# Breaks in a TensorE weight stream: nine 64-column products and one drain in place of twelve 40 x 40 products

## The chip, the cores and the metric

The kernel runs on one core of one Trainium2 chip. The metric is the device time of one execution in microseconds (us). The kernel before was timed in three runs: 1138.95, 1139.14 and 1139.16 us, median 1139.14 us. One further execution was taken by the hardware profiler; all rows below are from it.

## What is computed

Two transformer-like blocks are applied to x of 256 positions by 1024 channels, all in float32. Cut to what matters here:

```python
# first block
h = rmsnorm(x, norm_mix_g)
bg, cg, xv, q, k, v, z, a, b, ga, gb = split(h @ w_in)
y_a = short_conv_branch(bg, cg, xv, conv_a_w) @ w_a_out
y_b = gdn_branch(q, k, v, z, a, b, ...) @ w_b_out      # gated delta rule, chunks of 64
x = x + (sigmoid(ga) * y_a + sigmoid(gb) * y_b) @ w_o
x = x + conv_ffn(rmsnorm(x, norm_ffn_g), w_up, ffn_conv_w, w_down)
x = rmsnorm(x, norm_final_g)
# second block
qa, ka, va, qr, kr, vr, gr, gate_a, gate_b = split(rmsnorm(x, norm1_g) @ w_in_2)
y = sigmoid(gate_a) * (attention(qa, ka, va) @ w_proj_a) + sigmoid(gate_b) * (retention(qr, kr, vr, gr) @ w_proj_b)
x = x + y @ w_out
x = x + square(relu(rmsnorm(x, norm2_g) @ w_up)) @ w_down
```

Nearly all the work is products of the 256 positions with weight matrices, which are each used once.

## The kernel before

All weights are cut into 177 blocks of 1 MB, each of 16 tiles of 128 x 128. `plan()` writes their order `SEQ` out by hand: n is the number of a block, and (kind, j) its name, as ("u1", 3). Every engine walks the same order. For block n, SyncE loads it into one of four slots of `raw` (`load(n)`, once block n-4 has been used), ScalarE rounds it to the high part `wh` (L980), VectorE subtracts to get the low part `wl` (L1343), and TensorE multiplies. Each tile takes three products of type fp32r (a single-pass form of float32), high by high, high by low, and low by high, with a weight tile or an activation tile as the stationary operand and 256 moving columns. These are the lines L540 (blocks 0 to 2), L597 (kinds va and vr) and L609 (all others). So a block is 48 products in a row, each with a weight load of its own, and the last of them adds one to the semaphore `mm`.

What else TensorE has to do (norm sums, delta rule, attention, retention) are steps that `schedule()` hangs on a block; `stream(n)` puts the steps of `TODO[n-1]` between the products of block n. Among them: the sum for a norm (L625, in blocks 1, 49, 82 and 146), the head sums (L664: eight products with one moving column, and L683 and L684), the row broadcasts of the delta rule (L714 to L716, fp32r with 256, 128 and 128 moving columns), and the retention (L932, L942). Long runs of blocks have no step: blocks 36 to 48 (z, gb, wb, wo), 52 to 81 (u1, d1), 131 to 145 and 149 to 176.

Before the first product of a block, `stream(n)` waits for the low part (`wl`), for the PSUM buffer that VectorE must have emptied (`ev`), and then, if n is in the table `PAUSE`, calls `pause(n)`. In the kernel before `pause` is one small product: 40 x 40, plain float32, from the identity matrix into the PSUM tile `psA[4]`, whose result nobody reads. The table names twelve blocks: 36, 41, 42, 50, 52, 95, 115, 117, 129, 131, 147 and 149. The tile `onesr`, which the change uses, is a 128 x 128 tile of ones in fp32r, written once at the start for L683 and L684.

Of the kernel before, what the change touches and what calls it, by code (L numbers as in the profile page):

```python
# [247 lines left out]

TODO = schedule()

PAUSE = {n: "short" for n in (36, 41, 42, 50, 52, 95, 115, 117, 129, 131, 147, 149)}

LASTS = (AT[("wo", 3)], AT[("d1", 10)], AT[("w2", 3)])
AHEAD = {n + 1 for n in LASTS}
# [34 lines left out]
def program(nc, wts, par_d, x_d, abw_d, sums_d, mask_d, md_d, dr_d, out_d):  # L289
    with ExitStack() as ctx:  # L290
        def sb(name, shape, dt=F32, own=None):
            return (own or ctx).enter_context(nc.sbuf_tensor(name, shape, dt))

        sem = {name: ctx.enter_context(nc.semaphore("s_" + name)) for name in SEMS}
# [13 lines left out]
        onesr = sb("onesr", [P, P], F32R)  # L308
# [96 lines left out]
        psA = [psP[i // 2][:, i % 2] for i in range(6)]  # L405
# [14 lines left out]
        ident = par[:, PAR["ident"]:PAR["ident"] + P]  # L420
# [70 lines left out]
        def _(pe):  # L491
# [51 lines left out]

            def pause(n):

                pe.matmul(psA[4][:, 0, 0:40], ident[0:40, :], ident[0:40, 0:40], start=True, stop=True)

            def stream(n):

# [24 lines left out]
                if n < 3:  # L574
                    mm = begin(n, prs, ring(key), dict(zip(at, beside)))
                    mm.then_inc(sem["mm"], 1)
                    return
                if n in PAUSE:
                    pause(n)
# [1404 lines left out]
```

## Time and profile before

| | before |
|---|---|
| median of 3 runs | 1139.14 us |
| profiled execution, its own time | 1140.72 us |
| span from first to last instruction in it | 1138.8 us |
| TensorE products busy | 1127.7 us, 99% of the span |
| VectorE, ScalarE, GpSimd busy | 66%, 52%, 14% |
| DMA | 192 MB, mean 169 GB/s |
| granted TensorE clock | 1.00 over the span |

Products overlap each other in the records: one is shown from its start until its result is out, some 0.28 us, while the next starts after 0.11 to 0.12 us. So the pace of the stream is read from the starts of products, or from how many start in a stretch, and not from the length of one. In a count over a window, about 2.4 products reach over its edge and are taken off. "PEld" is the weight load that belongs to a product; the plain float32 product of the pause shows as two of each.

### The profile page before, as it was taken

The page shows a single profiled execution, that of the slowest core. Times are in us where ns is not written, and L with a number is a line of the kernel's source. Part 1 is how long each engine was busy: PE and PEld are TensorE (multiplying, and loading weights), DVE is VectorE, ACT ScalarE, POOL GpSimd, SP SyncE. Part 2 cuts the span into 40 slices and gives each one's busy share as a digit, 9 for nine tenths or more (in the row PEclk, how much of TensorE's full clock was granted, in tenths as well). Part 3 has the DMA queues.
Part 4 walks back from the last instruction along what each step waited for, and adds up shares of the span by engine and source line. Part 5 has one row for each costly group of instructions (what it writes and reads, how often), then busy time and mean ns, then how long its engine had stood idle before and what let it go on. Part 6 is the DMA issues. An engine that isn't in the chain of part 4 may idle for free.

```text
span 1138.8 us, 23332 instructions
## 1 busy us (share of the span) xinstructions
PE 1127.7 (99%) x10334; PEld 1104.8 (97%) x10334; DVE 746.8 (66%) x853; ACT 589.2 (52%) x698; POOL 163.8 (14%) x108
## 2 busy tenths in 40 slices
PE   9999999999999999999899999999999999999998
PEld 7999999999999999999899999999889999999998
DVE  7888765253566997786779667654666557666453
ACT  7676442423755764564665434424797446434341
POOL 0002532000232100000446100000011012301010
PEclk9999999999999999999999999999999999999999
DMA  8445423243465555555555444345444555555552
GB/s 308 136 153 177 151 86 109 75 148 112 148 222 189 182 190 203 200 186 189 181 181 184 163 172 149 123 162 169 176 142 156 185 191 201 176 204 193 185 191 106
DMA packets 27603, 192.29 MB, mean 169 GB/s; under 512 B 3056, under 2 KB 3184, under 8 KB 4848
## 3 DMA queue, kind: packets, MB, share of 16 engines
q1 hardware_dynamic: 27504, 190.82, 48.7%
q8 instruction: 81, 1.33, 0.4%
q14 instruction: 18, 0.15, 0.0%
HBM read 189.76 MB, written 1.05 MB: 168 GB/s over the span
## 4 chain that ended last, share of the span: by engine, by line
PE 45%; ACT 4%; DVE 1%; issue 1%; ACTq 0%
PE psS L609 24%; PE psP L609 11%; PE psS L597 7%; ACT wh L980 1%; ACT t L1290 1%; PE psP L906 1%; PE psP L883 1%; DVE wl L1343 0%; ACT L964 0%; ACT L1073 0%; PE psP L894 0%; ACT L1061 0%; PE psP L917 0%; PE psP L683 0%; PE psP L684 0%
## 5 line engine op out<-in xcount | busy, mean ns | idle before, releaser
L1343 DVE TENSOR_TENSOR wl<-raw,wh 128x2048 fp32r<-128x2048 f32 (+1 forms) x178 | 418.6, 2354 | 132.1 <-ACT wh L980 130.9
L980 ACT ACTIVATE wh<-raw 128x2048 fp32r<-128x2048 f32 x176 | 336.9, 1915 | 252.6 <-DMA raw<-in_wts 246.5
L609 PE MATMUL psS<-Yh,wh 128*128 128x256 f32 x1056 | 300.5, 285 | 1.9 <-issue 1.7
L609 PE MATMUL psS<-Yl,wh 128*128 128x256 f32 x1056 | 292.8, 277 | 0.0
L609 PE MATMUL psS<-Yh,wl 128*128 128x256 f32 x1056 | 292.8, 277 | 0.0
L609 PE MATMUL psS<-Xh,wh 128*128 128x256 f32 x848 | 240.1, 283 | 0.0
L609 PE MATMUL psS<-Xl,wh 128*128 128x256 f32 x848 | 236.0, 278 | 0.0
L609 PE MATMUL psS<-Xh,wl 128*128 128x256 f32 x848 | 236.0, 278 | 0.0
L609 PEld LDWEIGHTS psS<-Yh,wh 128*128 128x128 f32 x1056 | 198.8, 188 | 5.2 <-issue 3.8
L609 PEld LDWEIGHTS psS<-Yl,wh 128*128 128x128 f32 x1056 | 198.7, 188 | 2.5 <-issue 1.9
L609 PEld LDWEIGHTS psS<-Yh,wl 128*128 128x128 f32 x1056 | 198.4, 188 | 0.0
L609 PEld LDWEIGHTS psS<-Xh,wh 128*128 128x128 f32 x848 | 159.9, 189 | 1.8 <-issue 0.5
L609 PEld LDWEIGHTS psS<-Xl,wh 128*128 128x128 f32 x848 | 159.8, 188 | 0.0
L609 PEld LDWEIGHTS psS<-Xh,wl 128*128 128x128 f32 x848 | 159.5, 188 | 0.0
L1349 DVE SCALAR_TENSOR_TENSOR acc<-y,par,acc 128x254 f32<-128x254 f32 (+1 forms) x176 | 73.3, 481 | 8.1 <-ACT acc L1028 8.1
L1343 DVE TENSOR_TENSOR y<-psS,rb 128x512 f32<-128x512 f32 x62 | 42.7, 688 | 52.6 <-PE psS L609 48.6
L597 PE MATMUL psS<-wh,Yh 128*128 128x256 f32 x224 | 63.5, 284 | 0.0
L597 PE MATMUL psS<-wh,Yl 128*128 128x256 f32 x224 | 62.4, 278 | 0.0
L597 PE MATMUL psS<-wl,Yh 128*128 128x256 f32 x224 | 62.3, 278 | 0.0
L1773 POOL TENSOR_TENSOR t<-t,mix 128x512 f32<-128x512 f32 x12 | 15.7, 1306 | 289.2 <-ACT t L1290 224.5
L609 PE MATMUL psP<-Zh,wh 128*128 128x256 f32 x192 | 53.0, 276 | 0.0
L609 PE MATMUL psP<-Zl,wh 128*128 128x256 f32 x192 | 53.0, 276 | 0.0
(269 smaller groups left out, 1942.5 us busy)
## 6 DMA issues: line engine op xcount, KB each, us to landing
raw<-in_wts SPq DMA_DIRECT2D x176, 1024.0 KB, 4.8
raw<-in_wts SPq DMA_DIRECT2D x2, 512.0 KB, 5.9
gdn<-in_x SPq DMA_DIRECT2D x1, 1024.0 KB, 7.5
out<-head SPq DMA_DIRECT2D x4, 256.0 KB, 2.1
head<-in_x SPq DMA_DIRECT2D x1, 516.0 KB, 4.1
head<-in_x SPq DMA_DIRECT2D x1, 512.0 KB, 6.0
xf<-in_dr SPq DMA_DIRECT2D x1, 512.0 KB, 5.7
xf<-in_md SPq DMA_DIRECT2D x1, 384.0 KB, 6.1
```

The source lines that it names most:

```text
L597: mm = pe.matmul(o, a[:, kk_, t * P:(t + 1) * P], b, start=(p == 0 and t == 0 and i == 0), stop=(p == 14 and i == 2), skip_group_check=True)
L609: mm = pe.matmul(bank[:, half], a[:, n % SLOTS, p, :], b[:, kk_, :], start=(first and i == 0), stop=(last and i == 2), skip_group_check=True)
L883: mm = pe.matmul(dst, qa[:, h, t * P:(t + 1) * P], ka[:, h, 0:n], start=True, stop=True)
L906: mm = pe.matmul(quad(1)[:, 0], va[:, jt, h * P:(h + 1) * P], att_p[i % 2][:, q], start=(q == 0), stop=(q == n - 1))
L980: act.activation(wh[:, n % SLOTS], raw[:, n % SLOTS], ACT.Copy).then_inc(sem["wh"], 1)
L1290: a = act.activation(y_[:, f], quad(i % 2)[:, f], ACT.Identity, scale=pcol("gn_g", 4 * h + f), bias=pcol("gn_b", 4 * h + f))
L1343: return dve.tensor_tensor(out, a, b, op)
L1349: dve.scalar_tensor_tensor(out=out, in0=a, scalar=s, in1=b, op0=op0, op1=op1).then_inc(sem[name], 1)
L1773: pool.tensor_tensor(out, a, b, op).then_inc(sem[name], 1)
```

## The change

The table now says of each block what kind of break precedes it, and there are two kinds. "drain" (block 36) issues no product: TensorE waits until `mm` is 36, that is until the last product of block 35 is complete. "half" (blocks 50, 51, 52, 115, 129, 130, 147, 148, 149) issues one fp32r product with the whole 128 x 128 tile of ones stationary and 64 moving columns, into the same PSUM tile, unread as before. Blocks 41, 42, 95, 117 and 131 have no break any more; 51, 130 and 148 have one that had none.

```diff
-PAUSE = {n: "short" for n in (36, 41, 42, 50, 52, 95, 115, 117, 129, 131, 147, 149)}
+PAUSE = {36: "drain", 50: "half", 51: "half", 52: "half", 115: "half", 129: "half", 130: "half", 147: "half", 148: "half", 149: "half"}
...
             def pause(n):
 
-                pe.matmul(psA[4][:, 0, 0:40], ident[0:40, :], ident[0:40, 0:40], start=True, stop=True)
+                if PAUSE[n] == "drain":
+                    pe.wait_ge(sem["mm"], n)
+                elif PAUSE[n] == "half":
+                    pe.matmul(psA[4][:, 0, 0:64], onesr[:], onesr[:, 0:64], start=True, stop=True)
```

## Rows read from the trace of the kernel before

**Rows 1.** The page: busy times, and the shares of the last chain.
```profile
PE 1127.7 (99%) x10334; PEld 1104.8 (97%) x10334; DVE 746.8 (66%) x853; ACT 589.2 (52%) x698; POOL 163.8 (14%) x108
...
PE psS L609 24%; PE psP L609 11%; PE psS L597 7%; ACT wh L980 1%; ACT t L1290 1%; PE psP L906 1%; PE psP L883 1%; DVE wl L1343 0%; ACT L964 0%; ACT L1073 0%; PE psP L894 0%; ACT L1061 0%; PE psP L917 0%; PE psP L683 0%; PE psP L684 0%
```

**Rows 2.** Windows: stretch, its length, PE busy (products), clock, DMA share, GB/s.
```profile
301.10:335.50 34.40, 34.40 (x290) 1.00 0.62 215
336.10:374.00 37.90, 37.90 (x336) 1.00 0.57 195
392.50:550.10 157.60, 157.60 (x1392) 1.00 0.57 194
...
883.30:964.80 81.50, 81.50 (x721) 1.00 0.57 194
983.20:1129.90 146.70, 146.70 (x1296) 1.00 0.53 184
```

**Rows 3.** Timeline, PE, break before block 36: start us, us, instruction.
```profile
300.32 0.28 PE L609 MATMUL psS<-Xh,wl 128*128 128x256 f32 x1
300.54 0.41 PE L546 MATMUL psP<-par 40*128 40x40 f32 x2
300.88 0.38 PE L609 MATMUL psS<-Xh,wh 128*128 128x256 f32 x1
301.10 0.28 PE L609 MATMUL psS<-Xl,wh 128*128 128x256 f32 x1
```

**Rows 4.** Timeline, PE, the last product before and the second after block 50's break.
```profile
380.29 0.28 PE L609 MATMUL psS<-Yh,wl 128*128 128x256 f32 x1
...
381.06 0.28 PE L609 MATMUL psS<-Yl,wh 128*128 128x256 f32 x1
```

**Rows 5.** Timeline, PE then PEld, short fp32r products within block 14.
```profile
100.98 0.22 PE L715 MATMUL psP<-R,selw 128*128 128x128 f32 x1
101.04 0.28 PE L716 MATMUL psP<-negc,identr 128*128 128x128 f32 x1
...
101.32 0.28 PE L609 MATMUL psS<-Xl,wh 128*128 128x256 f32 x1
...
100.86 0.19 PEld L715 LDWEIGHTS psP<-R,selw 128*128 128x128 f32 x1
100.98 0.19 PEld L716 LDWEIGHTS psP<-negc,identr 128*128 128x128 f32 x1
101.09 0.19 PEld L609 LDWEIGHTS psS<-Xh,wh 128*128 128x128 f32 x1
```

**Rows 6.** Timeline, DVE then PE, the wait before block 129's break.
```profile
870.50 0.68 DVE L1343 TENSOR_TENSOR y<-psS,rb 128x512 f32<-128x512 f32 x1
...
871.33 0.38 PE L546 MATMUL psP<-par 40*128 40x40 f32 x2 [0.71 <-DVE y L1343]
871.64 0.39 PE L609 MATMUL psS<-Yh,wh 128*128 128x256 f32 x1
871.86 0.28 PE L609 MATMUL psS<-Yl,wh 128*128 128x256 f32 x1
```

**Rows 7.** Groups by line, PE: 303 to 328; 400 to 540; 47.2 to 51.4; 52.8 to 57.6.
```profile
L609 PE MATMUL psS<-Xh,wh 128*128 128x256 f32 x59 | 16.6, 281 | 0.0
...
L609 PE MATMUL psS<-Yh,wl 128*128 128x256 f32 x267 | 73.7, 276 | 0.0
...
L609 PE MATMUL psS<-Xh,wh 128*128 128x256 f32 x13 | 3.6, 276 | 0.0
...
L609 PE MATMUL psS<-Xh,wh 128*128 128x256 f32 x15 | 4.2, 281 | 0.0
```

**Rows 8.** The same after two waits: 566.3 to 567.9, and 872.3 to 882.4.
```profile
L609 PE MATMUL psS<-Yh,wl 128*128 128x256 f32 x5 | 1.4, 281 | 0.0
...
L609 PE MATMUL psS<-Yh,wh 128*128 128x256 f32 x31 | 8.6, 276 | 0.0
```

**Rows 9.** Timeline, DVE, the low parts of blocks 49 to 51.
```profile
370.91 7.79 DVE L1343 TENSOR_TENSOR wl<-raw,wh 128x2048 fp32r<-128x2048 f32 x3
```

## The prediction, made before the change was built

> **What bounds the kernel.** I read the page's busy line first. TensorE's products fill 99% of the span and its weight loads 97%, VectorE 66% and ScalarE 52%, and the last chain is led by L609 and L597 [rows 1]. So a nanosecond between two products is on the path, unless it ends at a wait for another engine. What there is to find is in the pace of the stream, and the windows show that it has two. From 301.10 to 335.50 there are 290 products; less the 2.4 that overlap the edges, and less the 0.54 us of the break before block 41, 33.86 / 287.6 = 117.7 ns each. From 392.50 to 550.10 it is 157.60 / 1389.6 = 113.4, from 983.20 to 1129.90 146.70 / 1293.6 = 113.4, and from 883.30 to 964.80 81.50 / 718.6 = 113.4; 336.10 to 374.00 gives 37.90 / 333.6 = 113.6, its first few products still settling [rows 2]. The granted clock is 1.00, that is 2.4 GHz, in each of them, so neither pace is a throttled one. A pace once taken holds over hundreds of products. I call them slow (117.8) and fast (113.3 when settled); they differ by 4.4 ns a product, 0.21 us a block of 48. The pace can also be told from the mean record of L609: 281 ns in the slow stretch, 276 in the fast one [rows 7].
>
> Where does a stream change pace? At breaks. The slow stretch from block 36 goes through the break at 41 unchanged and turns fast at the break at 42, where the second window begins. After the breaks at 52, 131 and 149 the stream is fast [rows 2]. Steps with short products can do the opposite: the stretches before and after one group of L664 have 276 and then 281 ns [rows 7]. So a break costs its own time, and it also throws dice for what follows. Both have to be priced.
>
> **Price of a pause.** From slow: last product of block 35 at 300.32, second product of block 36 at 301.10 [rows 3]. That is 0.78 us for two steps that take 0.236 without a break: 0.54 us. From fast: 380.29 to 381.06 is 0.77 against 0.227, again 0.54 us [rows 4]. The pause's first pass starts 0.22 us after the last product, not 0.12, and the next full product 0.34 us later [rows 3]: its loads are not brought ahead under the product before. Eleven pauses: 11 x 0.54 = 5.9 us. The twelfth, at 129, stands behind a wait that VectorE ends; from pause to first product it is 0.31 us, and that is all it costs [rows 6]. Removed: 6.2 us.
>
> **Price of a half.** The trace has no fp32r product of 64 columns; the nearest are L715 and L716, 128 columns, full 128 x 128 stationary. Their loads start 0.12 us apart and the next one 0.11 after (100.86, 100.98, 101.09), in step with the stream: they are brought ahead. From the start of L715 to that of the second full product is 0.34 us [rows 5] for three steps, two short products and one full one, which is 0.113 for each. So a short product costs one load slot, 0.11 to 0.12 us; I take 0.12. The lower end is 0.11. The upper end is a half that, like the pause, is not brought ahead: 0.22 to its start, 0.21 to the next, 0.22 to the second, less the 0.227 of two plain steps, 0.42. Added: 9 x 0.12 = 1.1 us (1.0 to 3.8).
>
> The Trainium skill, "TensorE: Matmul & The Clock Gate", section "LDWEIGHTS (loading the stationary operand)", says that a load's time goes by its columns, P / 1.2 ns, and not by rows. For 128 columns that is 107 ns, and 64 moving columns save nothing: 9 x 0.107 = 1.0 us as an estimate by that page. The spacing of the loads here, 0.11 to 0.12, agrees [rows 5].
>
> **Price of the drain.** The trace has no wait of TensorE for its own product; the nearest is a wait for VectorE. That copy starts at 870.50 and lasts 0.68, and TensorE's first product after it starts at 871.33, so 0.15 us after the end; from a first full product to the second it is 0.22 (871.64 to 871.86) [rows 6]. The last product of block 35 lasts 0.28 [rows 3]. So 0.28 + 0.15 + 0.22 = 0.65 against 0.236: 0.4 us. The bounds are 0.2 (if the event travels at once) and 0.6 (if the sequencer needs as long again). Behind this wait on TensorE only the products of block 36 are queued, and VectorE, which copies their result, waits 0.4 us more. Added: 0.4 us.
>
> **Sum of direct costs.** -6.2 + 1.1 + 0.4 = -4.7 us. What could hide it is a weight block that isn't ready. The low parts of 49 to 51 are finished at 378.70 [rows 9], while the products of block 50 start after the break at 380.3 [rows 4] and those of 51 one block, 5.4 us, later: 1.6 and 7 us ahead at least, and block 51 gains 0.4. The wait for VectorE at 871 is fed by products a few us earlier, so it moves along. I hide nothing; if the cover at block 50 were gone, the saving of one pause, 0.5 us, would go with it.
>
> **Price of the pace.** Blocks 36 to 41 are slow before: 6 x 48 x 4.4 ns = 1.3 us to be had if the drain restarts the stream fast. Blocks 42 to 48 are fast, after the break at 42 that is now gone: 7 x 48 x 4.4 = 1.5 us to be lost if it restarts slow. After the halves, the stretches at stake are from 52 (1392 products, 6.1 us), from 130 (721, 3.2 us), from 149 (1296, 5.7 us) [rows 2], and from 115 (four blocks, 0.8 us).
>
> Forecast: the drain restarts fast, and each group of halves leaves its stretch fast. 1139.14 - 4.7 - 1.3 = 1133.1 us. In the profiled execution's terms, the span goes from 1138.8 to 1132.8; its own time was 1140.72, 1.6 above the median and 1.9 above its span, and both differences stay. Why fast: the three long stretches after pauses are all fast, a half disturbs the loads less than a pause does, and of two restarts after waits one is fast (276 ns after 872); the other is slow (281 after 566) [rows 8].
>
> **Rivals.** A. The drain restarts slow; no break follows until the norm in block 49, so all of 36 to 48 is slow. 1139.14 - 4.7 + 1.5 = 1135.9. For it: the restart at 566 [rows 8].
>
> B. The other side: the halves turn fast into slow at the last of a group, at both norms. Mechanism: a half shifts the loads against the products by part of a step, as L664 does from 276 to 281 [rows 7], and three in a row end on the odd side. Price: 6.1 + 5.7 = 11.8 us. 1139.14 - 6.0 + 11.8 = 1144.9; with 130's stretch too, 1148.1. It makes the kernel slower than before from 6.0 / 0.0044 = 1360 slow products on. Against it: the pauses at the same places ended fast [rows 2].
>
> C. One long stretch alone turns slow (after 52 or after 149): 1139.14 - 6.0 + 6.1 = 1139.2, or 1138.8; with A's drain and 130's stretch 1139.1.
>
> D. The halves are not brought ahead: 3.8 in place of 1.1, 1135.8. Against it: [rows 5].
>
> E. Pace does not hang on breaks at all, and each stretch keeps what it has: 1139.14 - 4.7 = 1134.4. The Trainium skill, same page, section "Back-to-back issue gap", would have it so: N / 2.4 + 2.5 ns at full clock, 109 ns for 256 columns, one value whatever stands before. The windows have 113.4 and 117.7 at one and the same clock [rows 2], so the measured rows speak against it.
>
> **How the numbers follow.** Forecast 0.40, A 0.17, D 0.03, E 0.05: faster. C 0.11: within 0.2%. B 0.24: slower. About 0.2% (2.3 us) is what a measurement of this kernel can tell from no change. Faster 0.65, same 0.11, slower 0.24. The likeliest case's own range is 1131.5 to 1134.5: between 550 and 880, where steps and products mix, the stream restarts from other phases and may fall either way by 1.5 us. For 8 in 10 the range has to reach B: 1131.3 to 1145.5.
>
> **What would show it.** In the trace after: each half's load within 0.12 us of the load before it, and the second full product of its block 0.34 to 0.35 us after the last one of the block before (D: 0.65); the second product of block 36 0.6 to 0.7 us after the last of block 35; records of L609 of 276 ns from block 36 to 48 (A: 281), and 276 over the long stretches (B: 281 from 52 and 149 on, and 0.21 us more for each block). I am wrong if a half acts on the pace otherwise than a pause does, which no row here can settle.

## The result

| | before | after |
|---|---|---|
| median | 1139.16 us (1138.80 to 1140.03) | 1136.67 us (1136.37 to 1137.28) |
| profiled execution, its own time | 1140.72 us | 1136.62 us |
| its span | 1138.8 us | 1134.8 us |

The change makes the kernel faster: ratio 0.9977, 95% interval 0.9970 to 0.9985, that is 2.5 us. The forecast was 6.0 us. The sign and the range held, the size did not.

The page after, busy line and shares of the last chain. It answers to [rows 1], and nothing but the line numbers has moved (L609 is L612, L597 is L600, L1343 is L1346).

```profile
PE 1123.8 (99%) x10319; PEld 1102.6 (97%) x10319; DVE 748.7 (66%) x853; ACT 588.7 (52%) x698; POOL 161.8 (14%) x108
...
PE psS L612 24%; PE psP L612 11%; PE psS L600 7%; ACT wh L983 1%; ACT t L1293 1%; PE psP L909 1%; PE psP L886 1%; DVE wl L1346 0%; ACT L967 0%; ACT L1076 0%; PE psP L897 0%; ACT L1064 0%; PE psP L920 0%; PE psP L686 0%; PE psP L687 0%
```

Windows of the trace after, all products of TensorE (columns as in [rows 2]; the third number in the brackets is the count). They answer to [rows 2].

```profile
300.70:335.00 34.30, 34.30 (x294) 1.00 0.61 216
336.10:370.00 33.90, 33.90 (x291) 1.00 0.53 185
392.50:548.00 155.50, 155.50 (x1375) 1.00 0.57 196
883.30:960.00 76.70, 76.70 (x679) 1.00 0.57 196
983.20:1125.00 141.80, 141.80 (x1254) 1.00 0.53 183
...
775.50:797.00 21.50, 21.50 (x185) 1.00 0.56 196
```

By the prediction's way of counting: the first two are 34.30 / 291.6 = 117.6 and 33.90 / 288.6 = 117.5 ns a product, slow. The second of them was fast before. The three long stretches are fast: 155.50 / 1372.6 = 113.3, 76.70 / 676.6 = 113.4, 141.80 / 1251.6 = 113.3. The last row covers blocks 115 to 118: 21.50 / 182.6 = 117.7, slow. Before, the same four blocks, with the short product at 117 in them, were fast:

```profile
778.30:799.80 21.50, 21.50 (x190) 1.00 0.58 196
```

190 products less the 2 of the pause and the 2.4 at the edges, in 21.50 - 0.54 us: 112.9 ns.

The drain, timeline of the trace after, TensorE. It answers to [rows 3].

```profile
299.52 0.28 PE L612 MATMUL psS<-Xh,wl 128*128 128x256 f32 x1
300.03 0.19 PEld L612 LDWEIGHTS psS<-Xh,wh 128*128 128x128 f32 x1 [0.44 <-issue]
300.06 0.35 PE L612 MATMUL psS<-Xh,wh 128*128 128x256 f32 x1 [0.26 <-PE psS L612]
300.25 0.28 PE L612 MATMUL psS<-Xl,wh 128*128 128x256 f32 x1
```

From the last product of block 35 to the second of block 36 there are 300.25 - 299.52 = 0.73 us for two steps of 0.236: the drain costs 0.50 us.

The half before block 50, timeline after. It answers to [rows 4].

```profile
379.91 0.28 PE L612 MATMUL psS<-Yh,wl 128*128 128x256 f32 x1
379.92 0.19 PEld L549 LDWEIGHTS psP<-onesr 128*128 128x128 f32 x1
380.03 0.19 PE L549 MATMUL psP<-onesr 128*128 128x64 f32 x1
380.03 0.19 PEld L612 LDWEIGHTS psS<-Yh,wh 128*128 128x128 f32 x1
380.05 0.36 PE L612 MATMUL psS<-Yh,wh 128*128 128x256 f32 x1
...
380.25 0.28 PE L612 MATMUL psS<-Yl,wh 128*128 128x256 f32 x1
```

The loads stand 0.11 us apart, and from the last full product to the second after it there are 0.34 us for three steps. A half is one more load slot, 0.113 us.

Where the 4.1 us between the two profiled executions lie, by the starts of the blocks (after less before): blocks 0 to 35 -0.82, though no code differs there; the break at 36 -0.03; the pauses at 41 and 42 gone -0.97; 42 to 48 now slow +1.36; 49 to 52 -0.70; 81 to 93 -0.70, again with no code of the change in it; 95 -0.54; 114 to 118 -0.16; 127 to 131 -0.80; 146 to 149 -0.78. The places that the change touches sum to -2.6, the two others to -1.5. The 2.6 is near the 2.5 between the medians, and the profiled execution of before was 1.6 us above its median, so the two others are probably that excess. This isn't shown, since there is one trace of before: its block 35 ends at 300.6 us, within the 299.8 to 300.8 of the sixteen traces with a changed table, but its blocks 81 to 93 take 84.0 us, and in all the sixteen they take 82.6 to 83.5.

### The profile page after: what moved, and what is told of

Its sections match the earlier page's. It is cut to its first block, busy times and chain, and to the rows that moved or that the text cites. A ratio compares the mean times of both kernels' runs of the same rounds, so it can differ in the third digit from the quotient of the medians.

```text
span 1134.8 us, 23303 instructions
## 1 busy us (share of the span) xinstructions
PE 1123.8 (99%) x10319; PEld 1102.6 (97%) x10319; DVE 748.7 (66%) x853; ACT 588.7 (52%) x698; POOL 161.8 (14%) x108
## 4 chain that ended last, share of the span: by engine, by line
PE 44%; ACT 4%; DVE 1%; issue 1%; ACTq 0%
PE psS L612 24%; PE psP L612 11%; PE psS L600 7%; ACT wh L983 1%; ACT t L1293 1%; PE psP L909 1%; PE psP L886 1%; DVE wl L1346 0%; ACT L967 0%; ACT L1076 0%; PE psP L897 0%; ACT L1064 0%; PE psP L920 0%; PE psP L686 0%; PE psP L687 0%
## 5 line engine op out<-in xcount | busy, mean ns | idle before, releaser
L1346 DVE TENSOR_TENSOR wl<-raw,wh 128x2048 fp32r<-128x2048 f32 (+1 forms) x178 | 419.6, 2359 | 131.1 <-ACT wh L983 129.9
L612 PE MATMUL psS<-Yh,wh 128*128 128x256 f32 x1056 | 300.5, 285 | 2.0 <-issue 1.7
L612 PE MATMUL psS<-Yl,wh 128*128 128x256 f32 x1056 | 293.0, 277 | 0.0
L612 PE MATMUL psS<-Yh,wl 128*128 128x256 f32 x1056 | 293.0, 277 | 0.0
L612 PE MATMUL psS<-Xh,wh 128*128 128x256 f32 x848 | 240.0, 283 | 0.3 <-PE psS L612 0.3
L612 PE MATMUL psS<-Xl,wh 128*128 128x256 f32 x848 | 235.9, 278 | 0.0
L612 PE MATMUL psS<-Xh,wl 128*128 128x256 f32 x848 | 235.9, 278 | 0.0
L612 PEld LDWEIGHTS psS<-Yh,wh 128*128 128x128 f32 x1056 | 199.0, 188 | 5.0 <-issue 3.8
L612 PEld LDWEIGHTS psS<-Yl,wh 128*128 128x128 f32 x1056 | 198.8, 188 | 2.5 <-issue 1.9
L612 PEld LDWEIGHTS psS<-Yh,wl 128*128 128x128 f32 x1056 | 198.3, 188 | 0.0
L612 PEld LDWEIGHTS psS<-Xh,wh 128*128 128x128 f32 x848 | 159.9, 189 | 2.1 <-issue 0.9
L612 PEld LDWEIGHTS psS<-Xl,wh 128*128 128x128 f32 x848 | 159.9, 189 | 0.0
L612 PEld LDWEIGHTS psS<-Xh,wl 128*128 128x128 f32 x848 | 159.4, 188 | 0.0
L1346 DVE TENSOR_TENSOR y<-psS,rb 128x512 f32<-128x512 f32 x62 | 42.7, 688 | 50.3 <-PE psS L612 46.6
L600 PE MATMUL psS<-wh,Yh 128*128 128x256 f32 x224 | 63.4, 283 | 0.0
L600 PE MATMUL psS<-wh,Yl 128*128 128x256 f32 x224 | 62.3, 278 | 0.0
L600 PE MATMUL psS<-wl,Yh 128*128 128x256 f32 x224 | 62.3, 278 | 0.0
L612 PE MATMUL psP<-Zh,wh 128*128 128x256 f32 x192 | 53.0, 276 | 0.0
L612 PE MATMUL psP<-Zl,wh 128*128 128x256 f32 x192 | 53.0, 276 | 0.0
```

What stands on the lines that cost most here:

```text
L600: mm = pe.matmul(o, a[:, kk_, t * P:(t + 1) * P], b, start=(p == 0 and t == 0 and i == 0), stop=(p == 14 and i == 2), skip_group_check=True)
L612: mm = pe.matmul(bank[:, half], a[:, n % SLOTS, p, :], b[:, kk_, :], start=(first and i == 0), stop=(last and i == 2), skip_group_check=True)
L1346: return dve.tensor_tensor(out, a, b, op)
```

## The experiments

All kernels compute the same output; only the table `PAUSE` and the products whose result nobody reads differ. "Fast" and "slow" are the two paces of the stream. The times of one group of runs are from one chip, with the kernel before timed beside them: 1139.38 us in the first group, 1140.11 in the second, 1139.72 in the third and in the fourth.

### No break at all

```diff
-PAUSE = {36: "drain", 50: "half", ...}
+PAUSE = {}
```

> The changed kernel with an empty table of breaks. Theory A, a break acts only on what follows it and a fast stream needs none: block 36 stays slow as with the drain, the long stretches 52 to 81, 130 to 146 and 149 to 176 stay fast, and 115 to 118 are fast too. 0.5 us less for the drain, 9 x 0.113 = 1.0 less for the halves, 0.85 less for four blocks that turn from 5.65 to 5.44 us: 1136.7 - 2.35 = 1134.3 us. Rival B, the halves keep or make the long stretches fast, which the norm in the block before leaves unsettled: 5.65 us a block from 50 and from 147 on, +6 to +12 us: 1141 to 1147.

Measured: 1141.27 us, ratio 1.0040 (1.0018 to 1.0063). Of twelve times nine are 1140.9 to 1141.9 and three 1151.3 to 1152.3. The ratio has all twelve in it; the medians alone stand at 1.0017. Windows of the execution of 1152.28 us, same columns:

```profile
392.50:548.00 155.50, 155.50 (x1322) 1.00 0.56 189
...
983.20:1125.00 141.80, 141.80 (x1206) 1.00 0.55 186
```

155.50 / 1319.6 = 117.8 and 141.80 / 1203.6 = 117.8: both long stretches are slow. This is one of the three long executions; of the nine others no trace was taken, and their time is nearest to one long stretch slow (theory A's 1134.3 + 6.1 = 1140.4, an estimate). Not one of the twelve has theory A's time, so it is out: the breaks are worth far more by the pace than they cost.

### Without the half before 115

```diff
-115: "half",
+
```

> The changed kernel without the half before block 115. Theory A, that half turned the fast stream slow until block 119: blocks 115 to 118 of 5.44 us in place of 5.65 and no half: 1136.7 - 0.85 - 0.11 = 1135.7. Rival, the turn comes from the form of the products, which changes between block 114 (activation stationary) and 115 (weights stationary), with or without a break: 1136.6.

Measured: 1136.73 us (1136.21 to 1137.21), ratio 0.9977 (0.9968 to 0.9986). Blocks 115 to 118, window of its trace:

```profile
775.60:797.00 21.40, 21.40 (x184) 1.00 0.57 197
```

21.40 / 181.6 = 117.8: slow without the half too. The stream turns at the passage from the products of L600 (kind vr) to those of L612 (kind gr): up to the last of L600 the products start 113 ns apart, from the first of L612 on 117 to 119, with nothing between them. The half does not prevent it.

### Without the drain

```diff
-36: "drain",
+
```

> The changed kernel without the drain before block 36. Theory A, the drain costs 0.5 us and turns nothing: slow from 36 to 48 either way, 1136.2. Rival, the drain sets a state of the stream that the norm in block 49 needs to come out fast: 5.65 us a block from 50 on, above 1141.

Measured: 1142.61 us (1142.35 to 1143.28), ratio 1.0030 (1.0019 to 1.0041): 5.9 us more than the changed kernel, and 5.9 more than the kernel without the half before 115, which ran beside it. Windows of its trace:

```profile
336.10:370.00 33.90, 33.90 (x290) 1.00 0.55 187
392.50:548.00 155.50, 155.50 (x1322) 1.00 0.56 189
883.30:960.00 76.70, 76.70 (x679) 1.00 0.58 195
```

36 to 48 are slow with and without the drain, and it saves its 0.50 us. But the norm in block 49 leaves the stream slow, and the three halves at 50 to 52 leave it so: 155.50 / 1319.6 = 117.8. The stretch from 129 on is fast as after. So here the drain decides the pace of a stretch that begins thirteen blocks later, although each block between lasts 5.65 us in both traces (block 36, with its restart, 5.73 behind the drain).

### The short products back at 41 and 42

```diff
+41: "short", 42: "short",
```

Here, and in the later kernels with a "short", `pause` also has the 40 x 40 product of the kernel before as a third kind.

> The changed kernel with the small float32 products back before blocks 41 and 42, the rest as changed. Theory A, the pace after 42 was theirs: blocks 42 to 48 fast, 7 x 0.21 = 1.5 us less, against 2 x 0.54 = 1.1 us for the two: 1136.3. Rival, after the drain the stream stands otherwise to them than before, and they leave it slow: 1137.8.

Measured: 1136.40 us (1136.21 to 1136.54), ratio 0.9974 (0.9964 to 0.9984). 42 to 48 are fast again, window of its trace:

```profile
336.30:370.00 33.70, 33.70 (x300) 1.00 0.55 189
```

33.70 / 297.6 = 113.2. The pair costs 1.08 and gives back 7 x 0.21 = 1.5, as theory A has it.

### Only the drain and the half at 130

```diff
-PAUSE = {36: "drain", 50: "half", ...}
+PAUSE = {36: "drain", 130: "half"}
```

> Only the drain at 36 and the half at 130 are left; seven halves that follow or stand in a fast stream are gone, and that at 129. Theory A: the stream leaves each norm fast by itself when it came in fast or came in from the drain's stream (block 49 after: fast before its half), and a half there only costs its 0.113 us: 8 x 0.113 = 0.9 us less than the changed kernel, 1135.8 us, and blocks 50 to 80 and 150 to 175 last 5.44 us each. Rival B: the halves hold the pace after the norms: blocks 50 to 80 last 5.65, +6 us, and perhaps those from 147 on too, 1141 to 1148. Block 129 may be slow for one block (0.2 us) until the half at 130.

Measured: median 1141.88 us, from 1133.78 to 1151.90; the ratio, without the two longest, is 1.0002 (0.9982 to 1.0021). The twelve times stand in clusters: 1133.8 (two), 1136.0 (the profiled one), 1141.3 to 1142.4 (five), 1144.1 to 1144.2 (two), 1151.7 to 1151.9 (two). Window of the profiled execution:

```profile
392.50:548.00 155.50, 155.50 (x1375) 1.00 0.58 196
```

There theory A holds: both norms leave fast with no half (155.50 / 1372.6 = 113.3), and what follows them is as after, less 0.113 us for each half. In the nine above 1141 a long stretch was probably slow, by their times; no trace shows which. So the drain by itself doesn't keep the long stretches fast in every execution. The halves buy no time where the norm leaves fast, but the changed kernel, which has them, shows no such time in 29 executions (the highest is 1138.1), nor does the kernel with three halves more on this same chip, in four: they seem to guard the long stretches. The last kernel of the third group bears on that.

### Two short products at 37 and 38

```diff
-PAUSE = {36: "drain", 50: "half", ...}
+PAUSE = {37: "short", 38: "short", 115: "short", 130: "half"}
```

> The way to use what was learned: two short fp32 products before 37 and 38 turn the slow stream fast as those before 41 and 42 did, no drain, a short product at 115 (which came out fast in the kernel before) in place of the half, and the half at 130 alone beside it. Theory A (a pair of them turns the slow stream wherever it stands): against the changed kernel -0.5 (drain) +1.1 (two shorts) -2.3 (blocks 38 to 48 fast, 11 x 0.21) -0.34 -0.34 -0.11 (seven halves) +0.43 -0.85 (115) = -2.9: 1133.7 us. Rival B (the turn needs the phase that it had at 41 and 42): blocks 38 to 48 stay 5.65 us; +2.3, and if the norm in block 49 then leaves slow, +6.1 more: 1136 to 1142.

Measured: 1142.99 us (1142.52 to 1153.43), ratio 1.0038 (1.0018 to 1.0057). Ten of the twelve times are 1142.5 to 1143.6, two are 1152.5 and 1153.4. Windows of its trace (1152.5 us, one of the two):

```profile
392.50:548.00 155.50, 155.50 (x1323) 1.00 0.56 187
883.30:960.00 76.70, 76.70 (x654) 1.00 0.55 187
```

They give 155.50 / 1320.6 = 117.7 and 76.70 / 651.6 = 117.7. Rival B, and more: the pair doesn't turn the slow stream here, as it did at 41 and 42, the norm leaves slow, and in this execution the half at 130 left it slow as well. One thing was as hoped: with the short product at 115, blocks 115 to 118 are fast, each 5.44 us from 116 on.

### The prices of five breaks

```diff
+38: "full32", 40: "rows40", 43: "drain", 46: "short",
...
+                elif PAUSE[n] == "full32":
+                    pe.matmul(psA[4][:, 0, 0:64], ident[:], ident[:, 0:64], start=True, stop=True)
+                elif PAUSE[n] == "rows40":
+                    pe.matmul(psA[4][:, 0, 0:64], onesr[0:40, :], onesr[0:40, 0:64], start=True, stop=True)
```

> One trace for the prices of five breaks in the stream 36 to 48, beside those of the changed kernel: before 38 a plain fp32 product with 128 rows stationary and 64 columns, before 40 an fp32r product with 40 rows and 64 columns, before 43 a second drain, before 46 the 40 x 40 fp32 product of the kernel before. Theory A (plain float32 makes the price: its loads are not brought ahead): full32 0.5 us or more, rows40 0.11. Rival B (the 40 rows make it): full32 0.23 (two passes), rows40 0.4. The drain costs 0.50 whatever the pace it ends. Total against the changed kernel +1.5 to +2.5 plus the paces.

Measured: 1137.12 us in one execution. Its timeline, TensorE, around the two new products and the short one. L618 is L612 here; L553 is the plain float32 product with 128 rows, L555 the fp32r product with 40 rows, L551 the 40 x 40 product. "PEld" rows are weight loads.

```profile
311.43 0.28 PE L618 MATMUL psS<-Xh,wl 128*128 128x256 f32 x1
311.54 0.33 PE L553 MATMUL psP<-par 128*128 128x64 f32 x2
...
311.88 0.28 PE L618 MATMUL psS<-Xl,wh 128*128 128x256 f32 x1
...
322.44 0.19 PEld L618 LDWEIGHTS psS<-Xh,wl 128*128 128x128 f32 x1
322.55 0.28 PE L618 MATMUL psS<-Xh,wl 128*128 128x256 f32 x1
322.75 0.18 PEld L555 LDWEIGHTS psP<-onesr 40*128 40x128 f32 x1
322.75 0.29 PE L555 MATMUL psP<-onesr 40*128 40x64 f32 x1
...
323.20 0.29 PE L618 MATMUL psS<-Yl,wh 128*128 128x256 f32 x1
...
356.78 0.28 PE L618 MATMUL psP<-Xh,wl 128*128 128x256 f32 x1
356.99 0.41 PE L551 MATMUL psP<-par 40*128 40x40 f32 x2
...
357.55 0.28 PE L618 MATMUL psP<-Xl,wh 128*128 128x256 f32 x1
```

Less the 0.227 of two plain steps: plain float32 with all 128 rows 0.45 - 0.227 = 0.22 us, two load slots; fp32r with 40 rows 0.65 - 0.227 = 0.42 us; the 40 x 40 product 0.77 - 0.227 = 0.54 us. Rival B: it is the 40 rows that make the price, since the product's start comes 0.20 us after the last one, not 0.11; the second pass of float32 adds 0.11 to it. The drain at 43 cost 0.50 as the one at 36 did.

The 40 rows don't make the load longer, they change when it starts: the load of the 40-row product is recorded with 0.18 us and that of a full one with 0.19, but it starts with its own product, 0.20 us after the product ahead, where a full load starts one product ahead of its own (322.44 for the product at 322.55). The Trainium skill, "TensorE: Matmul & The Clock Gate", section "LDWEIGHTS (loading the stationary operand)", puts a load's time by the columns of the stationary operand, P / 1.2 ns, an estimate of 107 ns for 40 rows as for 128. This trace agrees that the rows make next to no difference to the load's length (0.18 and 0.19 us as recorded); the 0.42 us are the price of loads that aren't brought ahead, not of a longer load.

One more thing in this trace: block 36 was fast after its drain, and block 43, whose drain came out of a slow stream again, was fast after its own.

### Three halves behind the drain

```diff
+37: "half", 38: "half", 39: "half",
```

> Three halves more, before 37, 38 and 39, in the slow stream that the drain leaves. Theory A: a half takes one load slot and leaves the pace as it is, slow stays slow: +3 x 0.12 = 0.35, 1137.0 us. Rival B: one of them turns the stream fast, as the half before 130 did when 129 was slow: 9 to 11 blocks win 0.21 each, -1.9 to -2.3 +0.35: 1134.7 to 1135.1 us. Rival C: it shifts the phase at which the norm in block 49 is met, and 50 to 81 turn slow, +6: 1142 to 1143.

Measured: 1134.89 us (1134.83 to 1135.33), ratio 0.9952 (0.9939 to 0.9965). Window of its trace:

```profile
301.30:335.00 33.70, 33.70 (x300) 1.00 0.63 220
```

33.70 / 297.6 = 113.2: fast all along, as the window from 336.30 to 370.00 is with the same count, and the time of rival B. But not for its reason in this execution: block 36, ahead of the first half, is fast already. The drain had restarted it so.

### The changed kernel again

> The changed kernel as it is, once more, on the chip of this group of runs. In the last group the drain at 36, with the same code ahead of it, left blocks 36 and 37 fast in two traces and slow in one. Theory A (the drain's restart is decided anew in each execution): times in two clusters, 1136.7 and, with 36 to 48 fast, 2.3 lower at 1134.4. Rival B (it is fixed for a program and a chip, and in the first group always slow): one cluster at 1136.7, as 15 runs of it had.

Measured: 1133.80, 1134.13, 1134.56, 1135.06 and 1138.12 us, median 1134.56, ratio 0.9961 (0.9949 to 0.9973). Restart after the drain, its timeline and a window:

```profile
300.48 0.28 PE L612 MATMUL psS<-Xh,wl 128*128 128x256 f32 x1
301.02 0.36 PE L612 MATMUL psS<-Xh,wh 128*128 128x256 f32 x1 [0.26 <-PE psS L612]
301.21 0.28 PE L612 MATMUL psS<-Xl,wh 128*128 128x256 f32 x1
```

```profile
301.20:335.00 33.80, 33.80 (x298) 1.00 0.63 219
336.10:370.00 33.90, 33.90 (x301) 1.00 0.58 201
```

33.80 / 295.6 = 114.3 with the first few products still settling, and 33.90 / 298.6 = 113.5: the drain restarted the stream fast, and the drop of 5.2 us against the kernel before is the forecast's 6.0 less 0.8 for blocks 115 to 118. In the first measurement all 15 times of the same program were near that of the slow restart (1136.4 to 1137.3), and here four of five are near that of the fast one. So it is not fixed for the program. The fifth, 1138.12, is neither, and has no trace.

### The halves without the drain

```diff
-36: "drain",
+37: "half", 38: "half", 39: "half",
```

> The halves before 37, 38 and 39 without the drain at 36. Theory A (the drain made the stream fast in the last group, the halves only kept it so): block 36 and all to 48 slow, 5.65 us each and 5.77 with a half, and the norm in block 49 may leave slow as it did without the drain: 1136.7 - 0.5 + 0.35 = 1136.6, or with 50 to 81 slow 1142.6. Rival B (the halves turn it): fast from 38 or 39 on, 1134.4.

Measured: 1143.31 us (1142.48 to 1146.80), ratio 1.0034 (1.0024 to 1.0044). Windows of the execution of 1146.79 us:

```profile
336.00:370.00 34.00, 34.00 (x291) 1.00 0.56 186
392.50:548.00 155.50, 155.50 (x1322) 1.00 0.56 188
891.00:967.00 76.00, 76.00 (x648) 1.00 0.54 182
1000.00:1130.00 130.00, 130.00 (x1149) 1.00 0.55 187
```

Theory A: the halves at 37 to 39 and at 50 to 52 leave a slow stream slow, and the norm between them leaves it slow. The stretch from 131 is slow here too (76.00 / 645.6 = 117.7); the last is fast, 130.00 / 1146.6 = 113.4, because in it the half at 148 did turn the stream: block 147 lasts 5.76 us, 148 5.57 and 150 5.44.

### Combined

```diff
+37: "half", 38: "half", 39: "half",
...
-115: "half",
+115: "short",
```

> Meant to beat both: the drain, halves before 37, 38 and 39, and at 115 the short fp32 product, which left 115 to 118 fast in two other kernels where the half and no break left them slow. Theory A: the kernel with the three halves, 1134.9, +0.43 for the dearer product, -0.85 for four fast blocks: 1134.5. Rival B: 115 turns as it did with the half, or the drain restarts slow and the halves leave it so: 1135.3 to 1137.5.

Measured: 1134.32 us (1133.74 to 1134.76), ratio 0.9953 (0.9941 to 0.9965). The drain restarts fast, 115 to 118 are fast:

```profile
773.50:795.00 21.50, 21.50 (x190) 1.00 0.58 196
```

21.50 / 187.6 = 114.6, first products settling. The changed kernel beside it had 1134.56. The three halves cost 0.34 here and buy nothing, and the short product gives 0.85 - 0.43 = 0.42: 0.1 us, within what the two can be told apart by.

### Without the halves at 147 to 149

```diff
-115: "half", 129: "half", 130: "half", 147: "half", 148: "half", 149: "half"
+129: "half", 130: "half"
```

> With drain and half 130 alone the times of one program fell in several clusters, 1133.8, 1136.0, 1141.3 to 1144.2 and 1151.7. Here the halves at 50, 51, 52 and 129 are back, those at 147 to 149 stay out. Theory A (three halves behind a norm hold the stretch that follows, whatever the phase in which the norm leaves the stream): 50 to 81 always fast, 147 to 176 fast or slow by execution: clusters at 1136.2 and 1141.9, none above. Rival B (the halves hold nothing): also a cluster near 1151. Rival C (the stretch after 147 is always fast): all at 1136.2.

Measured: ten of twelve times between 1133.3 and 1135.9, then 1136.6 and 1144.2; median 1134.35, ratio 0.9961 (0.9947 to 0.9976). Nothing near 1151. With the halves at 50 to 52 back, long slow stretches were seen once in twelve executions, against nine in twelve without any (the kernel with only the drain and the half at 130), though on two chips. It fits theory A; it does not show it, for in this trace the drain restarted fast, so that the stream came to the norm fast.

### Seven drains

```diff
-36: "drain",
+**{i: "drain" for i in range(36, 49, 2)},
```

> A drain before each of the blocks 36, 38, 40, 42, 44, 46 and 48; from the second on there are 0.50 us for each, 3.0 us in all. Theory A (each drain decides the pace anew, whatever stood before): fast and slow two-block stretches mixed within one trace, time 1136.7 + 3.0 - 0.43 for each block that is fast, between 1134 and 1139.7. Rival B (from a fast stream it always restarts fast, and the toss is only out of the slow one): once fast, all later ones fast; 1134.4 + 3.0 = 1137.4. Rival C (the pace ahead is kept): all seven alike.

Measured: 1139.07 us (1138.68 to 1139.56), ratio 0.9988 (0.9978 to 0.9998). In its trace the drains at 36, 38, 40, 42 and 44 restart slow (5.73 us for the block behind each), those at 46 and 48 fast (5.54). Timeline of the drains at 44 and 46 (columns: start us, us, instruction), and, as in [rows 7], the groups by line behind each, 347.6 to 352.8 and 359.2 to 364.2:

```profile
346.72 0.28 PE L612 MATMUL psS<-Yh,wl 128*128 128x256 f32 x1
347.26 0.36 PE L612 MATMUL psP<-Xh,wh 128*128 128x256 f32 x1 [0.26 <-PE psS L612]
...
358.52 0.28 PE L612 MATMUL psP<-Xh,wl 128*128 128x256 f32 x1
358.91 0.36 PE L612 MATMUL psP<-Xh,wh 128*128 128x256 f32 x1
```

```profile
L612 PE MATMUL psP<-Xl,wh 128*128 128x256 f32 x16 | 4.5, 281 | 0.0
...
L612 PE MATMUL psP<-Xl,wh 128*128 128x256 f32 x15 | 4.1, 276 | 0.0
```

Records of 281 ns behind the drain at 44 and of 276 behind that at 46: slow and fast. Rival C is out: the drain at 46 came out of a slow stream and restarted fast. Theory A, a toss at each drain in each execution, has against it that the ten times lie within 0.9 us. Rival B fits, but only one drain in this trace, that at 48, came out of a fast stream, and it doesn't hold for waits in general: in the trace before, the products ahead of the wait that ends at 565.7 start 113 to 114 ns apart, and it restarts slow [rows 8].

Nor is the drain at 46 like the other six. The restart there took 0.39 us, at the others 0.54 to 0.57. At the others the trace has the wait (L547) as an instruction of its own, and the load behind it starts 0.22 to 0.25 us after the event of the semaphore; at 46 there is none, and the load starts 0.06 us after it. The five drains from 36 to 44, alike in this, all restarted slow, as the two of the kernel with five prices both restarted fast. Why the wait at 46 stands otherwise, and whether that turned the stream, stays open.

### The changed kernel a third time

> The changed kernel on the chip of this group. Theory A (decided by execution): both 1136.7 and 1134.4 among its runs. Rival B (fixed for a program on a chip): one cluster at either of them, with a few tenths of spread from blocks 0 to 35.

Measured: nine times, all between 1136.43 and 1137.05, median 1136.59, ratio 0.9967 (0.9955 to 0.9980); drain slow. Rival B: one cluster, at the slow value.

### The combined kernel again

> The combined kernel (drain, halves before 37 to 39, short product at 115) once more. Theory A (it stands): 1134.3 us whatever the drain's restart does, since one of the halves turns a slow restart fast or none is needed. Rival B (halves don't turn it): where the drain restarts slow, 36 to 48 stay slow, 1134.3 + 2.7 = 1137.0, and the norm in block 49 may then leave slow as well, 1143.

Measured: 1134.38 us (1133.97 to 1138.06), ratio 0.9949 (0.9931 to 0.9968). Beside the changed kernel's 1136.59 this is 2.2 us less. The drain restarted slow, as in the changed kernel on the same chip, and the halves turned it: block 36 lasts 5.76 us, 37 5.76, 38 5.57, and from 40 on 5.44. Windows of its trace:

```profile
300.60:311.80 11.20, 11.20 (x97) 1.00 0.55 189
312.10:335.00 22.90, 22.90 (x203) 1.00 0.65 231
```

11.20 / 94.6 = 118.4, then 22.90 / 200.6 = 114.2, first products settling. This is the version to keep: it gave 1134.3 and 1134.4 us on two chips, with the drain fast on one and slow on the other. One of its eleven times was 1138.1.

## Why the prediction was right and where it failed

**The direct costs, -4.7: right.** The pauses cost 0.54 each, the half 0.113 (forecast 0.12, 0.10 behind the wait at 129), nine of them 1.0; the drain 0.50 (forecast 0.4, within its bounds; the second product of block 36 came 0.73 us after the last of block 35, just above the 0.6 to 0.7 named). -6.2 + 1.0 + 0.5 = -4.7. The reason given for the pause's price, loads that are not brought ahead, holds, and the forms kernel adds what causes it: the 40 rows. Rival D is out.

**"Price of the pace", the drain: failed.** "The drain restarts the stream fast" was to bring -1.3 in blocks 36 to 41. In the trace after, it restarts slow, and with the break at 42 gone blocks 42 to 48 are slow too: +1.5 in its place, rival A's term. This is the larger error, 2.8 us. It is not that the drain restarts slow as a rule. Of the twelve traces with a drain at 36, seven show slow (after, without 115, short at 41 and 42, drain and 130 alone, seven drains, the changed kernel a third time, combined again) and five fast. The forecast counted two restarts after waits, one of each kind [rows 8], and gave fast 0.40 against 0.17. But the fast one, at 872, has a pause between the wait and the stream [rows 6]; the only one of its two rows that is a wait with no product behind it, as the drain is, was the slow one at 566. If the rows leaned at all, it was the other way.

**The stretch from 115, 0.8 us: failed.** It was listed among what is at stake after the halves and forecast fast. It is slow in every trace with a half or with nothing before 115, and fast in every one with the 40 x 40 product. The change gave up a break that worked there for one that doesn't.

**Sum.** -4.7 + 1.5 + 0.8 = -2.4, measured -2.5. With a fast drain, -4.7 - 1.3 + 0.8 = -5.2, measured 1134.56 - 1139.72 = -5.2.

**The long stretches fast: right in the trace, for a weaker reason than given.** The text had it that the halves leave them fast and bring them there. They leave fast what is fast. For the norm in block 49 the sixteen traces with a changed table show: where the stream arrives fast, it leaves fast (eight traces); where it arrives slow behind a drain, it leaves fast (after, without 115, drain and 130 alone, the changed kernel a third time); where it arrives slow and no drain stood before, it leaves slow (no break, without the drain, shorts at 37 and 38, halves without the drain). So the event that rival B priced, long stretches lost at the norms, is real, but no trace shows a half doing it. Taking the drain away brings it on; it isn't the only way, since with the drain in place and the halves gone nine of twelve times were probably those of a long stretch lost.

**Cover and waits: right.** The gain of the pauses at 50 to 52 arrives whole, and the wait for VectorE at 129 moved along.

**Rival E, pace apart from breaks: out.** The Trainium skill, "TensorE: Matmul & The Clock Gate", section "Back-to-back issue gap", gives N / 2.4 + 2.5 ns, an estimate of 109 ns for 256 columns, as the gap of isolated products; for a stream of loads and products it has measured figures, some 81 ns at 128 columns and 131 at 512. The stream of this case lies between these two, but at two paces, 113.3 and 117.8 under one clock, and one table entry thirteen blocks ahead made the difference.

**"Both differences stay": failed for one of them.** The profiled execution of before was 1.6 above its median, probably by the two stretches that the change doesn't touch; that of after was at its median. The other stayed: its time is 1.8 above its span, 1.9 before.

## What to carry to other kernels

A stream of weight loads and products can run at two paces under the same clock, and anything that breaks its rhythm may change the one for the other: read the pace from counts over windows, stretch by stretch, and price a break by what follows it before pricing the break. A forecast that rests on which pace a restart takes needs a row of the same kind of restart (a bare wait is not a wait with a product behind it); even then it may fall otherwise in another execution or on another chip, and a version that is right whichever way it falls (here a break that works behind one that may not) is worth more than a cheap one. As a product, a break with all 128 rows is the cheap one, 0.11 us against 0.42, but cheap isn't the same as working: at 42 and at 115 it was the dear product with 40 rows that left the stream fast (at 37 and 38 it didn't).

## What the runs showed of the hardware beyond the forecast

- Two kernels whose streams show the same 117.8 ns for thirteen blocks leave the same norm in different paces, depending on whether a drain stood ahead of them: fast in four traces with it, slow in four without it. The stream carries a state that its pace doesn't show. Worth 5.9 us.
- A half between products of L612 in a fast stream left it fast in every trace; the fp32r product with 40 rows turned it slow in the one place where it stood. Out of a slow one it turned it in some places (130 in three traces, 148 in one, 38 in one) and not in others (50 to 52, 37 to 39, 130 in two).
- The restart after the drain at 36 hardly differs between the kinds: 0.541 us from the last product to the first and 0.192 or 0.193 to the second where it is slow, 0.540 and 0.195 where it is fast. What decides it stays open. Within one trace all drains that took 0.54 us or more out of a slow stream went the same way (five slow, in another two fast), and one program had the time of the slow restart in two groups of runs (24 executions within 1136.4 to 1137.3) and, in four of five executions, one near that of the fast restart in a third group, on another chip.
- Of the program with no break twelve executions fell in two groups 10 us apart.
